# Router products and token transposes made chunk by chunk, first expert's weights prepared ahead, norms rebuilt in a two-layer transformer block

### Which function is being tuned?

```python
def reference(...):
    ...
    for i in range(DEPTH):
        mod_l = (sc @ ada_w[i] + ada_b[i]).reshape(b, 6, 1, d)
        h_l = _modulate(_rmsnorm(x, norm_g[i, 0]), mod_l[:, 0], mod_l[:, 1])
        # kind 0: MLA, kind 1: windowed GQA; the same for the context with mod_c
        ...
        x = x + mod_l[:, 2] * y_l
        h_l = _modulate(_rmsnorm(x, norm_g[i, 1]), mod_l[:, 3], mod_l[:, 4])
        ...
        out = _swiglu(tokens, ...) if i % 2 == 0 else _moe(tokens, ...)
        x = x + mod_l[:, 5] * out[:n_lat].reshape(b, s, d)
    return _rmsnorm(x, final_norm_g)

def _moe(t, router_w, router_b, w_gate_up, w_down):
    logits = (t @ router_w) + router_b
    top_v, top_i = lax.top_k(logits, TOP_K)
    gates = jax.nn.softmax(top_v, axis=-1)
    combine = jnp.sum(jax.nn.one_hot(top_i, N_EXPERTS) * gates[..., None], axis=-2)
    for e in range(N_EXPERTS):
        y = y + combine[:, e:e + 1] * _swiglu(t, w_gate_up[e], w_down[e])
```

### What was edited?

The norms no longer use a reciprocal over all columns: the sums of squares are made as four products with 32 columns of ones, each into 32 partitions and a quarter of the columns, root and reciprocal run on that quarter, and a product with a broadcast column of the identity spreads the result back over 128 partitions. Squares and sums follow each chunk of the output product or of the dense SwiGLU instead of standing behind the last. In layer 0 the KV projection comes first, chunk by chunk, and the two inner norms stand between the Q projections. MLA weights go through a ring of 5 buffers. In layer 1 the K projection interleaves its two halves by chunk, and Q comes ahead of V. Of the MoE, the router products and the transposes are made for each chunk as it is ready. The first expert's selection matrix comes ahead of those of the others, and the first three weight items are split ahead of the first expert. The slots' weights and transposed selection matrices are made within the first expert. The diff, cut:

```diff
-PROJ0_COLS = (256, 128, 288)
+PROJ0_COLS = (288, 256, 128)
...
+MW_RING = 5
+FIRST_PARTS = (1, 0, 3, 2)
+RING = 3
...
-        GATHERS = ((tok_hi, xg_hi, 0), (tok_hi, xg_hi, 4), (tok_lo, xg_lo, 0), (tok_lo, xg_lo, 4))
+        GATHERS = ((tok_hi, xg_hi, 0), (tok_lo, xg_lo, 0), (tok_hi, xg_hi, 4), (tok_lo, xg_lo, 4))
+        TOKENS = ((0, 0, 0, 2), (0, 1, 0, 3), (0, 0, 4, 4), (0, 1, 4, 5),
+                  (1, 0, 0, 6), (1, 1, 0, 7), (1, 0, 4, 2), (1, 1, 4, 3))
...
-            sp.wait_ge(s_pj, 6)
-            for n in range(PAIRS):
+            sp.wait_ge(split_lo, BASE_PROJ0 + 3)
+            for n in range(MW_RING):
                 load(mw_raw[:, n, :], mla_w[n], mw_in[n])
             sp.wait_ge(ad["turned"], ADA_FIRST)
             for n in range(PAIRS):
                 for j in range(2):
                     ada_tile(0, n * 2 + (ADA_FIRST + j), n * 3 + j)
                 ada_tile(1, n, n * 3 + 2)
+                if n >= 1 and n + MW_RING - 1 < PAIRS:
+                    sp.wait_ge(m["w_lo"], 4 * n)
+                    load(mw_raw[:, n - 1, :], mla_w[n + MW_RING - 1], mw_in[n + MW_RING - 1])
             sp.wait_ge(m["w_lo"], 4 * PAIRS)
             c0 = 0
             for k, cols in enumerate(WO_COLS_0):
...
-            sp.wait_ge(wo[1]["done"], KC)
+            sp.wait_ge(split_lo, BASE_WO1 + len(WO_COLS_1))
...
-            def norm(key, chunks, width, nt, src, ready, bank, shift, dst_hi, parts, between=None):
-
-                for kc in range(chunks):
-                    ready(kc)
-                    act.activation(sq[:, kc, 0:nt], src(kc), ACT.Square).then_inc(norm_sem["sq"], 1)
-                act.wait_ge(*normed(key, "sum", 1))
+            def square(key, kc, dst, src):
+                act.activation(dst, src, ACT.Square).then_inc(norm_sem["sq"], 1)
+
+            def square_x(key, kc):
+
+                if kc >= RING:
+                    act.wait_ge(*normed(key, "sum", kc - RING + 1))
+                square(key, kc, sq_ring[:, kc % RING, :], x_t[:, kc, :])
+
+            def square_lat(key, kc):
+                if kc >= RING:
+                    act.wait_ge(*normed(key, "sum", kc - RING + 1))
+                square(key, kc, sq_ring[:, kc % RING, LAT], x_t[:, kc, LAT])
+
+            def root(key, chunks, width, nt, bank):
+
+                act.wait_ge(*normed(key, "sum", chunks))
                 act.wait_ge(s_eps, 1)
-                act.activation(rstd[:, 0:nt], bank[:, 0:nt], ACT.Sqrt, scale=1.0 / width,
+                act.activation(rstd[:, 0:nt // 4], bank[:, 0:nt // 4], ACT.Sqrt, scale=1.0 / width,
                                bias=eps_col[:, 0:1]).then_inc(norm_sem["rms"], 1)
-                if between:
-                    between()
-                if dst_hi is None:
-                    return
+
+            def widen(key, bank):
+                act.wait_ge(*normed(key, "spread", 1))
+                act.copy(rstd[:, :], bank[:, :]).then_inc(s_wide, 1)
+
...
+            def squares_after_wo(layer, base, square_one, mid):
+
+                for kc in range(KC):
+                    act.wait_ge(wo[layer]["added"], kc + 1)
+                    square_one(kc)
+                    if kc in mid:
+                        split(*mid[kc])
+
+            def squares_after_ffn(m0, m1):
+
+                for kc in range(m0, m1):
+                    act.wait_ge(ff["added"], ONE + 24 + (kc + 1))
+                    square_x("n11", kc)
...
+                    if last and item[0] == "down" and item[1] == 1:
+                        squares_after_ffn(max(item[4] - 2, 0), item[4])
...
-                         B[2 + k % 6][:, :]).then_inc(mo["tok"], 1)
-            act.wait_ge(*normed("n12", "lo", KC))
-
+            squares_after_wo(1, BASE_WO1, lambda kc: square_lat("n12", kc),
+                             {1: (BASE_WO1 + 3, KC * WO_COLS_1[3])})
+            root("n12", KC, D, TL, B[7])
...
+            def tokens(k0, k1):
+
+                for k in range(k0, k1):
+                    low, tt, c0, bank = TOKENS[k]
+                    act.wait_ge(mo["tok_turned"], k + 1)
+                    act.copy((tok_hi, tok_lo)[low][:, tt, c0 * P:(c0 + 4) * P], B[bank][:, :]).then_inc(mo["tok"], 1)
+
+            for kc in range(KC):
+                act.wait_ge(*normed("n12", "tmp", kc + 1))
+                act.activation(h_hi[:, kc, LAT], sq[:, kc, LAT], ACT.Identity,
+                               bias=norms_of(1, 1)[1](kc, 0)).then_inc(norm_sem["hi"], 1)
+                if kc == 1:
+                    m_split(0, 0)
+                if kc == 5:
+                    tokens(0, 2)
+            m_split(0, 1)
+            tokens(2, 6)
+            act.wait_ge(s_rt, 3)
+            act.activation(gate[:, :, 1:2], gate[:, :, 0:1], ACT.Exp).then_inc(s_gx, 1)
+            tokens(6, 8)
+            act.wait_ge(*normed("n12", "lo", KC))
+
             def xg_copy(done, j):
...
+                    if first and s == 2:
+                        put_copies()
...
-                dve.reciprocal(rstd[:, 0:nt], rstd[:, 0:nt]).then_inc(norm_sem["rstd"], 1)
-
-            def norm(key, chunks, nt, src, gains, shift, dst_hi, dst_lo, parts, rooted=False):
-
-                if not rooted:
-                    root(key, nt)
-                dve.wait_ge(*normed(key, "rstd", 1))
+                dve.reciprocal(rstd[:, 0:nt // 4], rstd[:, 0:nt // 4]).then_inc(norm_sem["rstd"], 1)
+
+            def norm(key, chunks, nt, src, bank, gains, shift, home, dst_hi, dst_lo, parts):
...
-                        dve.scalar_tensor_tensor(out=sq[:, kc, cs], in0=src(kc, cs), scalar=gains(kc, v),
-                                                 in1=rstd[:, cs], op0=ALU.mult, op1=ALU.mult).then_inc(norm_sem["tmp"], 1)
+                        dve.scalar_tensor_tensor(out=sq[:, home + kc, cs], in0=src(kc, cs), scalar=gains(kc, v),
+                                                 in1=bank[:, cs], op0=ALU.mult, op1=ALU.mult).then_inc(norm_sem["tmp"], 1)
...
+            def picks(e0, e1):
+                for e in range(e0, e1):
+                    for t in range(2):
+                        dve.tensor_scalar(pick[:, e, TL + t * P:TL + (t + 1) * P], iota[:, :],
+                                          slot_no[:, t, e:e + 1], None, ALU.is_equal).then_inc(mo["pick"], 1)
+
+            m_low(0, 0)
...
+            m_low(0, 0)
             dve.wait_ge(s_lgp, 1)
             for t in range(2):
-                dve.tensor_tensor(lg[:, t, :], B[0][:, t * NEXP:(t + 1) * NEXP], rb_b[:, :], ALU.add)\
+                dve.tensor_tensor(lg[:, t, :], B[t][:, 0:NEXP], rb_b[:, :], ALU.add)\
                    .then_inc(s_rs, 1)
...
+            m_low(0, 1)
...
+            picks(0, 1)
+            m_low(0, 2)
...
+            picks(1, NEXP)
...
-            def norm_sum(key, chunks, nt, bank):
-
-                for kc in range(chunks):
-                    pe.wait_ge(*normed(key, "sq", kc + 1))
-                    last = mm(bank[:, 0:nt], ones[:, :], sq[:, kc, 0:nt], kc == 0, kc == chunks - 1)
+            def norm_sum(key, kc, chunks, nt, src, bank):
+
+                w = nt // 4
+                pe.wait_ge(*normed(key, "sq", kc + 1))
+                for j in range(4):
+                    last = mm(bank[32 * j:32 * (j + 1), 0:w], ones[:, 0:32], src[:, j * w:(j + 1) * w],
+                              kc == 0, kc == chunks - 1)
                 last.then_inc(norm_sem["sum"], 1)
+
+            def norm_spread(key, nt, bank):
+
+                w = nt // 4
+                pe.wait_ge(*normed(key, "rstd", 1))
+                for j in range(4):
+                    last = mm(bank[:, j * w:(j + 1) * w], ident[:, 32 * j:32 * j + 1].to_broadcast([P, P]),
+                              rstd[:, 0:w], True, True)
+                last.then_inc(norm_sem["spread"], 1)
 
             def chunk_wait(key, kc, parts):
...
+            pe.wait_ge(split_hi, BASE_PROJ0 + 1)
+            slot = BASE_PROJ0 % SLOTS
+            wh, wl = slot_view(w_hi, slot, KC, PROJ0_COLS[0]), slot_view(w_lo, slot, KC, PROJ0_COLS[0])
+            KV_TILES = ((3, 0, P), (4, P, 2 * P), (5, 2 * P, 2 * P + ROPE))
+            for kc in range(KC):
+                chunk_wait("n01", kc, 2)
+                for b, c0, c1 in KV_TILES:
+                    mm(B[b][0:c1 - c0, :], wh[:, kc, c0:c1], h_hi[:, kc, :], kc == 0, False)
+                    mm(B[b][0:c1 - c0, :], wh[:, kc, c0:c1], h_lo[:, kc, :], False, False)
+            pe.wait_ge(split_lo, BASE_PROJ0 + 1)
+            for b, c0, c1 in KV_TILES:
+                for kc in range(KC):
+                    last = mm(B[b][0:c1 - c0, :], wl[:, kc, c0:c1], h_hi[:, kc, :], False, kc == KC - 1)
+                last.then_inc(s_pj, 1)
+
+            def q_down(k, c0, bank):
+                n, cols = BASE_PROJ0 + k, PROJ0_COLS[k]
                 pe.wait_ge(split_hi, n + 1)
                 pe.wait_ge(split_lo, n + 1)
                 wh, wl = slot_view(w_hi, n % SLOTS, KC, cols), slot_view(w_lo, n % SLOTS, KC, cols)
```

(242 more changed lines are left out.)

380 lines of the change are left out of this document (195 added, 185 removed).

### What does the profiler show before the change?

One profiled execution on the slowest core, in us unless ns is written; L12 is line 12 of the kernel. 1 busy time (PEld: TensorE's weight loads), 2 busy tenths in 40 slices (PEclk: granted clock), 3 DMA queues, 4 the chain that ended last, 5 costly groups with the idle time before them and its releaser, 6 DMA issues.

```text
span 1597.0 us, 21892 instructions
## 1 busy us (share of the span) xinstructions
PE 1428.5 (89%) x7973; PEld 1192.4 (75%) x7974; DVE 864.8 (54%) x1204; ACT 699.0 (44%) x1084; POOL 171.1 (11%) x145
## 2 busy tenths in 40 slices
PE   6759999988999999999758897779999999999986
PEld 3537778765788878888456666779898988898875
DVE  1456766635333242333535455337778887887443
ACT  3235656523321122121334444237666676676331
POOL 0002222200321312122002221000000000000000
PEclk8889999999999999999878888859999999999997
DMA  9043433452322243222013436218898998989430
GB/s 366 7 158 106 133 115 124 152 165 53 103 82 87 62 131 105 80 76 96 0 53 106 132 106 211 80 45 307 274 325 300 325 322 305 313 306 322 132 121 28
DMA packets 119673, 252.06 MB, mean 158 GB/s; under 512 B 7968, under 2 KB 81952, under 8 KB 118560
## 3 DMA queue, kind: packets, MB, share of 16 engines
q1 hardware_dynamic: 119584, 250.81, 47.2%
HBM read 249.74 MB, written 1.05 MB: 157 GB/s over the span
## 4 chain that ended last, share of the span: by engine, by line
PE 65%; DVE 16%; DMA 8%; ACT 6%; issue 4%; SPq 0%; POOL 0%; DVEq 0%; ACTq 0%; POOLq 0%
PE bank L1560 63%; DMA m_raw<-in_moe 6%; DVE m_lo L1467 4%; ACT m_hi L973 2%; DVE sq L1081 2%; DMA first_w<-in_ada 1%; DVE h_lo L1074 1%; DMA ada_raw<-in_ada 1%; DVE rstd L1058 1%; DVE pl_lo L1165 1%; PE bank L1869 1%; DVE w_lo L1053 1%; PE bank L1678 1%; DVE h_lo L1174 1%; DVE mw_lo L1179 1%
## 5 line engine op out<-in xcount | busy, mean ns | idle before, releaser
L1467 DVE TENSOR_TENSOR m_lo<-m_raw,m_hi 128x1536 fp32r<-128x1536 f32 (+1 forms) x192 | 309.4, 1621 | 101.7 <-ACT m_hi L973 100.2
L973 ACT CAST m_hi<-m_raw 128x1536 fp32r<-128x1536 f32 (+1 forms) x192 | 263.0, 1374 | 146.6 <-DMA m_raw<-in_moe 83.2
L1560 PE MATMUL bank<-h_hi,w_hi 128*128 128x512 f32 (+2 forms) x544 | 215.3, 396 | 47.5 <-DVE h_lo L1074 30.0
L1560 PE MATMUL bank<-h_hi,w_lo 128*128 128x512 f32 (+2 forms) x544 | 213.0, 392 | 0.0
L1560 PE MATMUL bank<-h_lo,w_hi 128*128 128x512 f32 (+2 forms) x544 | 212.3, 390 | 0.0
L1560 PEld LDWEIGHTS bank<-h_hi,w_hi 128*128 128x128 f32 (+1 forms) x544 | 105.0, 193 | 82.5 <-issue 46.3
L1560 PE MATMUL bank<-m_hi,xg_hi 128*128 128x384 f32 (+1 forms) x448 | 149.4, 334 | 8.9 <-issue 4.9
L1560 PE MATMUL bank<-m_lo,xg_hi 128*128 128x384 f32 (+1 forms) x448 | 146.3, 327 | 0.0
L1560 PE MATMUL bank<-m_hi,xg_lo 128*128 128x384 f32 (+1 forms) x448 | 146.3, 327 | 0.0
L1053 DVE TENSOR_TENSOR w_lo<-raw,w_hi 128x2048 fp32r<-128x2048 f32 (+4 forms) x49 | 112.4, 2303 | 59.8 <-ACT w_hi L823 33.4
L1560 PEld LDWEIGHTS bank<-h_lo,w_hi 128*128 128x128 f32 (+1 forms) x544 | 105.4, 194 | 22.5 <-issue 0.2
(11 more groups left out here) (274 smaller groups left out, 2931.7 us busy)
## 6 DMA issues: line engine op xcount, KB each, us to landing
m_raw<-in_moe SPq DMA_DIRECT2D x144, 768.0 KB, 5.9
ada_raw<-in_ada SPq DMA_DIRECT2D x80, 512.0 KB, 4.7
m_raw<-in_moe SPq DMA_DIRECT2D x48, 512.0 KB, 4.4
raw<-in_ffn_w_gate_up SPq DMA_DIRECT2D x44, 512.0 KB, 5.0
first_w<-in_ada SPq DMA_DIRECT2D x8, 1024.0 KB, 15.3
mw_raw<-in_mla SPq DMA_DIRECT2D x8, 640.0 KB, 7.8
raw<-in_ffn_w_down SPq DMA_DIRECT2D x8, 576.0 KB, 4.6
raw<-in_ffn_w_down SPq DMA_DIRECT2D x12, 384.0 KB, 3.6
```

Source lines behind the costliest of these rows:

```text
L973: act.copy(m_hi[:, slot, 0:size], m_raw[:, slot, 0:size]).then_inc(mo["w_hi"], 1)
L1467: dve.tensor_tensor(m_lo[:, slot, 0:cut], m_raw[:, slot, 0:cut], m_hi[:, slot, 0:cut].bitcast(f32), ALU.subtract).then_inc(mo["w_lo"], 1)
L1560: return pe.matmul(out_, lhs, rhs, start=start, stop=stop, skip_group_check=True)
```

### What were the times without the change?

| | before |
|---|---|
| time, median of 3 runs | 1602.68 us (1602.36 to 1605.05) |
| span of the profiled execution | 1597.0 us |
| PE matmul busy | 1428.5 us (89%) |
| DVE busy | 864.8 us (54%) |
| ACT busy | 699.0 us (44%) |
| DMA moved | 252.06 MB, mean 158 GB/s |
| chain that ended last | PE 65%, DVE 16%, DMA 8%, ACT 6%, issue 4% |
| PE busy and granted clock, 40 to 80 us | 31.28 us, 0.85 |
| 80 to 120 us | 22.99 us, 0.87 |
| 360 to 400 us | 31.95 us, 0.91 |
| 760 to 800 us, 800 to 840 us | 29.84 us, 0.87 and 22.83 us, 0.75 |
| 1020 to 1040, 1040 to 1060, 1060 to 1080 us | 10.54, 15.43, 15.08 us, 0.70, 0.59, 0.60 |
| 1160 to 1480 us, by stretches of 40 us | DMA share 0.89 to 0.93 |

### What did the forecast say?

Where the change acts no engine is full: PE waits at borders for norms, weight splitting or routing; between them PE, or the MoE's weight stream, sets the pace. Terms sum to 74 us, giving 1530 us, range 1500 to 1562.

### What happened to the run time?

Change in run time: -4.0%.

The changed kernel takes 1539.74 us (median of 4 runs, 1534.94 to 1545.28) against 1603.87 us (1602.36 to 1607.92, 4 runs) for the kernel before. The ratio is 0.9597 with a 95% interval of 0.9559 to 0.9636, so 64 us are gone. The profiled execution of the changed kernel is its slowest, 1545.28 us, and that of before is 1599.15 us, so the two traces differ by 54 us only.

The account below looks back on a forecast made before the run.

Parts of the forecast that it names:

- Start and inner norms: First 125 us: norm ahead of weight splitting and KV norm hidden behind the Q products give 18 us back.
- Border before the SwiGLU: Reciprocal of 3.36 us shrinks to a quarter, squares' sums move into the output product; 8 us with the earlier splits.
- Border before the GQA: 7.15 us of sums, 2.5 us of reciprocal and most of 11.7 us Q-weight wait go, K interleaved: 23 us.
- The reciprocal at a quarter of the width: Norms before SwiGLU and GQA: the 3.36 us reciprocal shrinks to a quarter, losing 2.5 us before the GQA.
- Start of the MoE: Router products overlap the norm, selection transposes and slot weights move into expert 0, weight stream starts earlier: 22 us.
- Last norm: The last norm of the kernel gives 3 us.
- The forecast's way to the other side: Splits and squares delay engines, ring of 5 makes attention wait for three refills: gains lost, 1612 us; chance slower 0.04.

### Why the forecast of 1530 us held, and which of its terms did not

The kernel went from 1603.87 to 1539.74 us, ratio 0.9597 (0.9559 to 0.9636); forecast were 1530 us and a range of 1500 to 1562 us. The main cause is idle time of TensorE (PE) that left two borders between stages: by the traces, 17.6 us before the first attention and 30.4 us between the dense SwiGLU and the windowed attention (GQA). With the second border alone put back as it was, the time rose by 17.6 us in the medians, the stage grew by 24.5 us, and PE's waits of 11.7 us for split Q weights and 3.6 us for the rotated Q returned. The first border was not put back alone; its gain is read from the traces, where the attention's first score product stands at 116.2 us before and at 95.5 to 98.6 us in seven traces of kernels with the change there. PE's busy time stayed (1428.5 and 1424.0 us). The part that lends the change its name, the MoE's start, is a small one: undone alone it cost 4.7 us in the medians, with intervals that overlap, and nothing between the MoE's norm and its last addition (553.3 against 553.5 us).

Term by term, with the two kernels' traces, which differ by 54 us in all:

- **Start and inner norms, 18 us forecast.** PE's wait of 14.0 us for MLA weights that stood behind two inner norms went, 2.9 us for the Q norm's low parts came in its place, and the attention's first product came 17.6 us earlier. The size and the wait that went are as forecast; 15.4 us lie between the first projection and the first score product. What moving the first norm ahead of the weights' splitting gives is known only as 2 to 8 us, since the first projection starts between 39.8 and 45.2 us from run to run, against 47.4 us in the one trace before.
- **Border before the SwiGLU, 8 us forecast.** This step failed: over both the MLA's end and the border only 1.4 us came (272.8 us before, 271.4 us now, from the first score product to the norm's first scaling), which is within the spread of other runs (269.4 to 273.9 us). From the output product's first addition to the norm 4.6 us came, but the attention ahead of it grew by 3.2 us. The forecast took the earlier split of the output weight as a gain of its own. It stood in ScalarE's stream ahead of the modulation rows (the products that prepare the scales and shifts of later norms) and waited there for its load, so PE waited 3.8 us for the rows. With that split put back behind the attention the weight wait of 5.0 us returned and the time was the same (1539.36 us): the early split returned as much as it took.
- **Border before the GQA, 23 us forecast.** 30.4 us came. The term was undersized: it left out the 3.6 us wait for the rotated Q. The rest, among it what the K products that now run during the norm give, was put back together, so what each part is worth was not told apart.
- **The reciprocal at a quarter of the width, 2.5 us forecast at each of two borders.** This failed too. The reciprocal itself fell from 3.36 to 0.95 us, but the result then has to be spread by a product, with one more wait for it. Before the SwiGLU the way from the last sum to the first product is 6.83 us before and 6.95 us after. With the full width put back PE waited 6.8 us before the GQA, where the changed kernel spends 6.1 us. What the narrow form does save, and the forecast did not count, is in the sums: the sum products behind the SwiGLU took 7.13 us at full width and 4.07 us in the narrow form. The kernel with the full width was 12.9 us slower in the medians, with intervals of the ratios that overlap slightly; the stretches that hold a norm explain 6.7 us of it, all five together, and the rest is not settled.
- **Start of the MoE, 22 us forecast.** This is the step that failed most. The first product of expert 0 did come 19.6 us earlier against the norm, but 6.1 us were left at its first silu and 2.3 us at the last addition. The forecast took the slots' weights and the turning of the selections as off the path once they stood inside expert 0. PE takes its products in order, so they held up expert 0 there: 3.72 us of waiting for 14 selections that VectorE made behind a weight's low part, 6.87 us for 32 one-column products that had taken 3.78 us, and 1.75 us of transposes. ScalarE could not split the next weight item for 12.95 us, and the weight stream, whose early start was to carry the gain on, ran out of free slots (DMA share 0.01 from 1025 to 1030 us). With that work left out the silu came 12.9 us earlier and the kernel took 1528.37 us. VectorE had been idle for 10.59 us ahead of that low part with the slot numbers at hand, so the 3.72 us hang on its order of work; no run tried the selections first.
- **Last norm, 3 us forecast.** 4.3 us came, between the last addition and the last store.

That the total came near is in part luck. The forecast's terms add up to 74 us, and the same terms in the two traces to 56 us, of which 2 us went again within the SwiGLU and the GQA: the MoE's start was put some 20 us too high and the border before the SwiGLU some 7 us, and the border before the GQA 7 us too low. The medians differ by 64 us, since the traced execution of the changed kernel is its slowest and that of before is under its median; which stages the 10 us between belong to, the two traces can't say. The range had room for either. The forecast's way to the other side, refills of the ring of five MLA weight buffers that hold up the attention, was not seen: PE has no wait for split MLA weights from 118 us to the attention's end. The attention from first score product to the first addition of its output took 222.6 us before and 225.8 us after, and with the early split put back, where it took 223.7 us, 2.9 us of waiting for the modulation rows went.

The Trainium skill, page "TensorE: Matmul & The Clock Gate", section "Step-by-step: what each phase is for", says that matmuls stay in program order and that only weight loads are pulled ahead. The trace agrees: PE stood 3.72 us before the slots' weights though the next weight item was ready, as its low part was made at 994.6 us, before the idle stretch of 10.59 us that VectorE had ahead of 1008.66 us.

### What carries over to other kernels?

Work that is moved from ahead of a stage into it is only hidden if the engine that executes it has slack there; here the first item of a weight stream was a bad place, since the split of the next item waited for its slot. Count a gain at the first result of the stage (here the silu) and again at its end, not at its first instruction. When weights are split early to save a wait, look at what stands behind the split in that engine's stream, and at whether the weight has landed by then. Compare a stretch with the same stretch in other runs before a difference of a few us is called a gain: equal work differed by up to 7.4 us here (550.2 to 557.6 us from the MoE's norm to its last addition, in five traces).

### What was not expected of the hardware?

Thirty-two one-column products took 3.78 us in a stretch where the granted clock rose to 0.84 (mean of 1065 to 1070 us) and 6.87 us at a granted clock of 0.50, 0.12 us and 0.21 us for each. After expert 0's first product PE made wide products at 0.50, idled for 3.72 us in which the granted clock rose to 1.00, made the one-column products at 0.50 again, and reached full clock only 18 us after the first product. Where the wide products ran on without that work, the clock rose 4 us after the first one. So the moved work cost twice, in its own time and in the item behind it, whose 12 products of 384 columns took 3.8 us against 2.0 us (0.52 us for one where it is 0.33 us at full clock). The runs don't tell whether the idle stretch or the one-column products kept the clock down.
